# Hybrid decoder layer on eight cores: the projection of the next token tile placed ahead of the retention step of the current one

## The chip, the cores and the metric

The kernel runs on one Trainium2 chip, on all eight of its cores. The cores share nothing while it runs: each one takes one prompt of 2048 tokens and 16 of the 128 decode tokens, and all of them run the same program. The metric is the device time of the slowest core, in microseconds (us). Each core has five engines, each with its own in-order instruction stream: PE (TensorE, matmuls and transposes), ACT (ScalarE), DVE (VectorE), POOL (GpSimd) and SP (SyncE, which only issues DMAs here). Matmul results land in PSUM, which has eight banks, numbered 0 to 7 in the code.

## The reference

One decoder layer: a SwiGLU feed-forward half step, a mixer, and a second feed-forward half step, each with a residual and a layer norm. The mixer runs two branches on the same projected input, and the changed code computes both:

```python
qa, ka, va, qr, kr, vr, gr, ga, gb = split(x @ w_in)
qr, kr = rotary(qr, pos), rotary(kr, pos) * 128 ** -0.5
# branch 1: attention in a window of 128, 8 query heads on 2 key/value heads
p = exp(qa @ ka.T / 8 + bias);  o_attn = (p @ va) / (p.sum() + exp(sink))
# branch 2: retention in chunks of 128 tokens, 4 heads of 128
scores = (qr @ kr.T) * decay_mask
inner  = scores @ vr
cross  = (qr * decay) @ s_prev                     # s_prev: state before this chunk
s      = chunk_decay * s_prev + k_tail.T @ vr      # state after this chunk
r = group_norm(inner + cross) * silu(gr)
y = (sigmoid(ga) * (o_attn @ w_ao) + sigmoid(gb) * (r @ w_ro)) @ w_o
```

The retention state is carried from chunk to chunk, so the 16 chunks of a prompt come one after the other.

## The kernel before

The tokens of a core are worked in two blocks. Block 0 holds tiles 0 to 7 (128 prompt tokens each) and tile 8 (the 16 decode tokens, called the sample tile); block 1 holds eight further prompt tiles. For each block the program runs `ffn_phase`, `mixer_phase`, `ffn_phase`. The mixer has two halves with a barrier between them: the first (called b1 here) makes the attention output `oaT` and the normalised retention output `rgn` of every tile; the second (b2) does the gates and the output projections. The change lies in b1 alone.

b1 has three pieces. `b1_tile(t, "A")` is the projection of one tile: 32 matmuls (L655), 8 for each of four PSUM banks. Bank 0 receives attention k and v (256 columns), bank 1 the retention q, bank 2 the retention k, bank 3 the retention v (512 columns each). After it, ACT copies out v (L662, L676), and DVE and POOL do the rotary step, for q first and then for k: DVE multiplies the bank by a decay column into the tile `qs` (L688), POOL reads `qs` three times (L691, L695, L697) and adds the products into `qh` or `kh` (L699). There is only one `qs`, so DVE's L688 for k waits until POOL has read the one for q.

`b0_all` projects the attention q and k of the whole block, after part A of tile 0. `b1_tile(t, "B")` is everything else of one tile, in this order: attention scores into banks 6 and 7 (L719), DVE scale and bias (L723), ACT exponential (L727), p times v into banks 0 and 3 (L734), division (L614 to L619), transposes of the attention output (L624) and of `qh` and `kh` (L636, banks 4 and 5) with their ACT copies (L628, L639), then retention: k times q into bank 1 (L743), the causal mask on DVE into `scm` (L745), `scm` times v and q times the state into bank 2 (L749, L752), the group norm (`gn_store`: DVE statistics L598 and L600, L601, POOL power L603, DVE normalise L607, which reads bank 2), k times v into bank 5 (L756), and the state update on DVE (L758, L761) and ACT (L764).

The order on each engine is the order in which the Python code calls `S.op`; there is no scheduler behind it. `Sched.op` records for each operation which tokens it reads and writes (`("ps", 2)` is PSUM bank 2), and makes an engine wait on a semaphore where another engine wrote or read the token last. A waiting instruction holds back everything behind it on its engine. While `S.pe_sync` is set, which it is for the sample tile, each PE instruction also waits for the one before it.

The sample tile's part B begins with DMAs that fill buffers laid over the projection weights `w1t`, so they wait for the last L655 of the block.

Of the kernel before, what the change touches and what calls it, by code (L numbers as in the profile page):

```python
# [7 lines left out]
BF16 = mybir.dt.bfloat16  # L8
AF = mybir.ActivationFunctionType
ALU = mybir.AluOpType  # L10
# [266 lines left out]
def build_nc(debug=False, max_stage=99, sub=99):  # L277
# [38 lines left out]
    with es:  # L316
        S = Sched()
        A = Arena(nc, SB_BASE, SB_END)
        ps = es.enter_context(nc.psum_tensor("ps", [128, 8, 512], F32))
# [3 lines left out]
        cst = A.alloc([128, NC1], F32)  # L323
# [5 lines left out]
        Sb = A.alloc([128, 4, 128], BF16)  # L329
# [10 lines left out]
        caus = cst[:, C_CAUS:C_CAUS + 128]  # L340
# [5 lines left out]
        def PS2(b, P=128):  # L346
# [14 lines left out]
             r=["rb", "cst"], w=[("ps", 0)])  # L361
# [165 lines left out]
        def mixer_phase(blk):  # L527
# [16 lines left out]
            qh = A.alloc([128, 4, 128], F32)  # L544
            kh = A.alloc([128, 4, 128], F32)
            khb = A.alloc([128, 4, 128], BF16)
            vrb = A.alloc([128, 4, 128], BF16)
            qhT = A.alloc([128, 4, 128], BF16)
            khT = A.alloc([128, 4, 128], BF16)
            et = [A.alloc([128, 512], F32) for _ in range(2)]  # L550
# [93 lines left out]
                            out=qhT32[:], in_=ps[:, bank, :].rearrange("p (a b) -> p a b", b=128)[:, :, 0:NS]),  # L644
                            r=[("ps", bank)], w=["qhT32"])

            def b1_tile(t, part):
                P, c0 = tile_geom(t)
                gt = blk * 8 + t if t < 8 else 16
                smp = (t == 8)  # L650
# [1 line left out]
                if part == "A":  # L652
                    for bank, (co, n) in enumerate(((512, 256), (768, 512), (1280, 512), (1792, 512))):
                        for kc in range(8):
                            S.op("pe", lambda e, kc=kc, bank=bank, co=co, n=n: e.matmul(  # L655
                                ps[0:P, bank, 0:n], lhsT=hT[:, kc, c0:c0 + P], rhs=w1t[:, kc, co - 512:co - 512 + n],
                                start=(kc == 0), stop=(kc == 7)), r=["w1a" if bank == 0 else "w1r", ("hT", t)], w=[("ps", bank)])
                    if smp and sub < 4.52:
                        return
                    slot = 1 + t  # L660
                    if not (smp and (KX & 1)):
                        S.op("act", lambda e, slot=slot: e.copy(out=vaug[0:P, slot, :, 0:64],  # L662
                                                                in_=ps[0:P, 0, 128:256].rearrange("p (g d) -> p g d", g=2)),
                             r=[("ps", 0)], w=[("vaug", slot)])
                    if (smp and not (KX & 2)) or (blk == 1 and t == 7):
                        S.op("act", lambda e: e.copy(out=kvout[0:P, :], in_=ps[0:P, 0, 0:256]), r=[("ps", 0)], w=["kvout"])
                        if smp and not (KX & 4):
                            S.op("sp", lambda e: e.dma_start(out=kws[:, 127, :], in_=kvout[0:NS, 0:128]), r=["kvout"],
                                 w=["kws_b"], dma="kws_b")
                            S.op("sp", lambda e: e.dma_start(out=vws[:, 127, :], in_=kvout[0:NS, 128:256]), r=["kvout"],  # L670
                                 w=["vws_b"], dma="vws_b")
                        elif not smp:
                            S.op("sp", lambda e: e.dma_start(out=kwp, in_=kvout[:, 0:128]), r=["kvout"], dma="kwp")
                            S.op("sp", lambda e: e.dma_start(out=vwp, in_=kvout[:, 128:256]), r=["kvout"], dma="vwp")
                    if not (smp and (KX & 8)):
                        S.op("act", lambda e: e.copy(out=vrb[0:P].rearrange("p a b -> p (a b)"), in_=ps[0:P, 3, :]),  # L676
                             r=[("ps", 3)], w=["vrb"])
                    if smp and not (KX & 16):
                        S.op("act", lambda e: e.copy(out=vr32[0:NS].rearrange("p a b -> p (a b)"), in_=ps[0:NS, 3, :]),
                             r=[("ps", 3)], w=["vr32"])  # L680
                    if smp and sub < 4.53:
                        return
                    cosv = rot[0:P, gt * 64:(gt + 1) * 64].unsqueeze(1).unsqueeze(1).to_broadcast([P, 4, 2, 64])
                    sinv = rot[0:P, 1088 + gt * 64:1088 + (gt + 1) * 64].unsqueeze(1).to_broadcast([P, 4, 64])
                    nsinv = rot[0:P, 2176 + gt * 64:2176 + (gt + 1) * 64].unsqueeze(1).to_broadcast([P, 4, 64])
                    for which, bank, dcol, dsth in (("q", 1, C_DQ, qh), ("k", 2, C_DK, kh)):
                        dv = cst[0:P, dcol + srow:dcol + srow + 4].unsqueeze(2).to_broadcast([P, 4, 128])
                        S.op("dve", lambda e, bank=bank, dv=dv: e.tensor_tensor(  # L688
                            out=qs[0:P], in0=ps[0:P, bank, :].rearrange("p (a b) -> p a b", b=128), in1=dv, op=ALU.mult),
                            r=[("ps", bank), "cst"], w=["qs"])  # L690
                        S.op("pool", lambda e: e.tensor_tensor(  # L691
                            out=tA[0:P].rearrange("p h (two d) -> p h two d", two=2),
                            in0=qs[0:P].rearrange("p h (two d) -> p h two d", two=2), in1=cosv, op=ALU.mult),
                            r=["qs", "rot"], w=["tA"])
                        S.op("pool", lambda e: e.tensor_tensor(out=tB[0:P, :, 0:64], in0=qs[0:P, :, 64:128], in1=nsinv, op=ALU.mult),  # L695
                             r=["qs", "rot"], w=["tB0"])
                        S.op("pool", lambda e: e.tensor_tensor(out=tB[0:P, :, 64:128], in0=qs[0:P, :, 0:64], in1=sinv, op=ALU.mult),  # L697
                             r=["qs", "rot"], w=["tB1"])
                        S.op("pool", lambda e, dsth=dsth: e.tensor_tensor(out=dsth[0:P], in0=tA[0:P], in1=tB[0:P], op=ALU.add),  # L699
                             r=["tA", "tB0", "tB1"], w=[which + "h"])  # L700
                    if smp and sub < 4.54:
                        return

                    return
                if sub < 2:
                    return
                if not smp:
# [29 lines left out]
                                    r=[("pT", g, kb), ("vaug", vslot), "vaug_ones"], w=[("ps", obank)])  # L737
                    attn_finish(t, P, c0)
                    qk_transposes(t, P, smp)
                    if sub < 3:  # L740
                        return
                    for h in range(4):
                        S.op("pe", lambda e, h=h: e.matmul(ps[:, 1, h * 128:(h + 1) * 128], lhsT=khT[:, h, :], rhs=qhT[:, h, :],  # L743
                                                           start=True, stop=True), r=["khT", "qhT"], w=[("ps", 1)])
                    S.op("dve", lambda e: e.tensor_tensor(  # L745
                        out=scm[:], in0=ps[:, 1, :].rearrange("p (a b) -> p a b", b=128),
                        in1=caus.unsqueeze(1).to_broadcast([128, 4, 128]), op=ALU.mult), r=[("ps", 1), "cst"], w=["scm"])
                    for h in range(4):
                        S.op("pe", lambda e, h=h: e.matmul(ps[:, 2, h * 128:(h + 1) * 128], lhsT=scm[:, h, :], rhs=vrb[:, h, :],  # L749
                                                           start=True, stop=first), r=["scm", "vrb"], w=[("ps", 2)])  # L750
                        if not first:
                            S.op("pe", lambda e, h=h: e.matmul(ps[:, 2, h * 128:(h + 1) * 128], lhsT=qhT[:, h, :], rhs=Sb[:, h, :],  # L752
                                                               start=False, stop=True), r=["qhT", "Sb"], w=[("ps", 2)])
                    gn_store(t, P, [(ps[:, 2, h * 128:(h + 1) * 128], [("ps", 2)]) for h in range(4)])
                    for h in range(4):
                        S.op("pe", lambda e, h=h: e.matmul(ps[:, 5, h * 128:(h + 1) * 128], lhsT=khb[:, h, :], rhs=vrb[:, h, :],  # L756
                                                           start=True, stop=True), r=["khb", "vrb"], w=[("ps", 5)])
                    S.op("dve", lambda e: e.tensor_tensor(out=Sst[:].rearrange("p a b -> p (a b)"), in0=ps[:, 5, :],  # L758
                                                          in1=Sst[:].rearrange("p a b -> p (a b)"), op=ALU.add),
                         r=[("ps", 5), "S"], w=["S"])  # L760
# [99 lines left out]
                        gn_store(t, P, [(ps[0:NS, 4 + h, 0:128], [("ps", 4 + h)]) for h in range(4)])  # L860
                    A.top = A_save

            if sub < 1:
                return
            for t in tiles:
                if t == 8 and (sub < 4.5 or (KX & 32)):
                    continue
                if t > 0 and sub < 4:
                    continue
                S.pe_sync = (t == 8)  # L870
                b1_tile(t, "A")
                S.pe_sync = False
                if t == 0:
                    b0_all()
                    S.pe_sync = False
                S.pe_sync = (t == 8)
                b1_tile(t, "B")
                S.pe_sync = False
            if sub < 6:
                return  # L880
# [143 lines left out]
KX = 0  # L1024
# [49 lines left out]
```

How the kernel before makes its waits and increments, by code:

```python
        def run(engname, eng):  # L225
            for _ in range(pad):
                eng.nop()
            for o in ops:
                if o["eng"] != engname:
                    continue
                for k, v in o["waits"].items():
                    eng.wait_ge(sems[k], v)
                ins = o["fn"](eng)
                if o["dma"] is not None:
                    ins.then_inc(sems[("dma", o["dma"])], 16)
                elif o["need_inc"]:
                    ins.then_inc(sems[("eng", engname)], 1)
```

## Time and profile before

| what | value |
|---|---|
| median of 2 runs | 2694.08 us (2692.82 to 2695.35) |
| profiled execution | 2704.29 us |
| its span, slowest core (core 4) | 2702.7 us |
| spans of the eight cores | 2654.6 to 2702.7 us |
| mean granted TensorE clock, dies 0 and 1 | 0.823 and 0.807 |
| busy share: PE, DVE, POOL, ACT | 69%, 26%, 17%, 15% |
| first half of the mixer, block 0 | about 375 to 885 us of the span |
| first half of the mixer, block 1 | about 1871 to 2109 us of the span |

A busy share is a mean over the whole span. The rows further down are cut to the stretches that the change touches. A timeline row gives the start on the span's clock, how long the group of instructions took, the engine, the line of the program and in brackets the idle time before it with what ended that. The granted clock is given as a fraction of full speed, so 0.50 is 1.2 GHz and 1.00 is 2.4 GHz.

### The profile page before, as it was taken

To read this page: it belongs to the slowest core of one execution; us is meant where nothing else is said; L and a number is where in the kernel's file an instruction comes from. 1 tells how busy PE (TensorE), PEld (TensorE's weight loads), DVE (VectorE), ACT (ScalarE), POOL (GpSimd) and SP (SyncE) were. 2 spreads that over 40 slices of the span, in tenths; PEclk is the share of its full clock that TensorE was granted. 3 is DMA by queue.
4 is the path that set the end of the run, shared out by engine and by line. 5 is a ranking of instruction groups with operands and counts; after the bars stand their busy time and mean duration, and the time that the engine had idled before them with its cause. 6 is when DMAs were issued, how large, how long until landed. Compare 5 with 4: busy or idle time off the path is not lost.

```text
span 2702.7 us, 25506 instructions; the slowest of 8 cores (2654.6 to 2702.7 us)
## 1 busy us (share of the span) xinstructions
PE 1856.3 (69%) x8611; PEld 914.6 (34%) x8718; DVE 695.0 (26%) x1253; ACT 411.1 (15%) x623; POOL 469.4 (17%) x570
## 2 busy tenths in 40 slices
PE   4988865555453467666889678886666277749888
PEld 2554433331221133214554233343333133323333
DVE  0112423440111123311114211133344123321125
ACT  2111112220000122101111111111222011211111
POOL 1221222331111000002220022222233000002210
PEclk8999987765555788858999889997656577879999
DMA  6887120001112700006881378731000710018851
GB/s 125 95 97 99 12 59 1 1 1 24 43 47 59 131 0 0 0 0 84 92 94 44 101 82 92 91 57 33 0 1 3 125 35 1 0 27 90 96 66 57
DMA packets 259460, 139.70 MB, mean 52 GB/s; under 512 B 207896, under 2 KB 231240, under 8 KB 259048
## 3 DMA queue, kind: packets, MB, share of 16 engines
q0 software_dynamic: 231840, 98.06, 30.6%
q1 hardware_dynamic: 27496, 40.02, 4.9%
q8 instruction: 74, 1.21, 0.2%
q14 instruction: 50, 0.41, 0.1%
HBM read 223.02 MB, written 15.16 MB: 88 GB/s over the span
## 4 chain that ended last, share of the span: by engine, by line
DMA 34%; PE 33%; issue 11%; DVE 9%; POOL 6%; ACT 5%; DVEq 0%; POOLq 0%; SPq 0%; another core or an unknown queue 0%; ACTq 0%
DMA sb<-f1u 10%; DMA sb<-f2u 10%; DMA sb<-w_in 9%; PE ps L500 8%; PE ps L940 6%; PE ps L969 3%; PE ps L473 3%; PE ps L655 2%; PE ps L933 2%; DMA sb<-st 2%; PE ps L843 2%; PE ps L575 1%; POOL sb L465 1%; ACT sb L727 1%; POOL sb L456 1%
## 5 line engine op out<-in xcount | busy, mean ns | idle before, releaser
L473 PE MATMUL ps<-sb,sb 128*128 128x352 bf16 (+2 forms) x3490 | 633.9, 341 | 153.2 <-DMA sb<-f2u 72.7
L473 PEld LDWEIGHTS ps<-sb,sb 128*128 128x128 bf16 x3520 | 341.7, 98 | 444.6 <-issue 186.4
L500 PE MATMUL ps<-sb,sb 128*128 128x512 bf16 (+1 forms) x1466 | 343.9, 385 | 30.1 <-DMA sb<-f1d 9.1
L479 DVE TENSOR_TENSOR sb<-sb,ps 128x352 bf16<-128x352 f32 (+2 forms) x220 | 128.6, 584 | 715.7 <-PE ps L473 674.1
L500 PEld LDWEIGHTS ps<-sb,sb 128*128 128x128 bf16 (+1 forms) x1496 | 147.3, 99 | 223.6 <-issue 66.8
L477 ACT ACTIVATE sb<-ps 128x352 f32<-128x352 f32 (+2 forms) x220 | 113.3, 515 | 648.8 <-PE ps L473 626.7
L940 PE MATMUL ps<-sb,sb 128*128 128x512 bf16 (+1 forms) x532 | 158.3, 447 | 58.3 <-DMA sb<-w_in 33.0
L655 PE MATMUL ps<-w1top,sb 128*128 128x512 bf16 (+3 forms) x528 | 151.1, 441 | 40.8 <-DVE sb L607 23.6
L426 POOL TENSOR_TENSOR sb<-sb,sb 128x1 f32<-128x1 f32 (+1 forms) x51 | 28.1, 552 | 842.5 <-DVE sb L424 842.2
L430 ACT ACTIVATE sb<-sb,sb 128x1024 f32<-128x1024 f32 (+1 forms) x51 | 63.2, 1240 | 543.0 <-DVE sb L428 543.0
L456 POOL DMA_DIRECT2D sb<-f1u x88 | 78.5, 893 | 334.6 <-DMA sb<-f1u 270.0
L456 POOL DMA_DIRECT2D sb<-f2u x88 | 78.4, 891 | 283.4 <-DMA sb<-f2u 264.6
L933 PE MATMUL ps<-sb,sb 128*128 128x512 bf16 (+1 forms) x132 | 58.6, 610 | 97.9 <-ACT sb L929 86.7
L417 DVE SCALAR_TENSOR_TENSOR sb<-ps,sb 128x1024 f32<-128x1024 f32 (+1 forms) x51 | 62.3, 1222 | 224.5 <-PE ps L969 120.8
L400 PE MATMUL ps<-sb,sb 128*128 128x128 f32 (+1 forms) x408 | 63.3, 300 | 73.1 <-DVE sb L433 54.4
L940 PEld LDWEIGHTS ps<-sb,sb 128*128 128x128 bf16 (+1 forms) x544 | 58.7, 110 | 161.7 <-issue 134.6
L655 PEld LDWEIGHTS ps<-w1top,sb 128*128 128x128 bf16 (+1 forms) x544 | 63.7, 120 | 121.5 <-issue 94.7
L969 PE MATMUL ps<-sb,sb 128*128 128x512 bf16 (+1 forms) x265 | 74.1, 427 | 23.9 <-ACT sb L964 21.5
L843 PE MATMUL ps<-sb,sb 16*128 16x128 f32 x128 | 48.7, 481 | 51.8 <-POOL sb L837 44.6
L400 PEld LDWEIGHTS ps<-sb,sb 128*128 128x128 f32 (+1 forms) x408 | 53.9, 158 | 87.1 <-issue 83.8
L432 DVE TENSOR_TENSOR sb<-sb,sb 128x1024 f32<-128x1024 f32 (+1 forms) x51 | 62.4, 1224 | 74.3 <-ACT sb L430 74.3
L943 ACT ACTIVATE sb<-ps 128x1024 f32<-128x1024 f32 (+1 forms) x34 | 34.8, 1023 | 270.2 <-PE ps L940 270.2
(129 smaller groups left out, 1565.7 us busy)
## 6 DMA issues: line engine op xcount, KB each, us to landing
sb<-f1u POOLq DMA_DIRECT2D x88, 256.0 KB, 5.8
sb<-f2u POOLq DMA_DIRECT2D x88, 256.0 KB, 5.8
sb<-f1d POOLq DMA_DIRECT2D x44, 256.0 KB, 5.5
sb<-f2d POOLq DMA_DIRECT2D x44, 256.0 KB, 5.4
sb<-xp SPq DMA_DIRECT2D x16, 512.0 KB, 8.9
sb<-w_in POOLq DMA_DIRECT2D x4, 2048.0 KB, 44.6
yp<-sb SPq DMA_DIRECT2D x16, 512.0 KB, 2.7
w1top<-w_in POOLq DMA_DIRECT2D x2, 3072.0 KB, 21.5
```

The lines of the kernel that those rows point to most:

```text
L400: S.op("pe", lambda e, kc=kc: e.transpose(out=ps[:, pbank + kc // 4, (kc % 4) * 128:(kc % 4) * 128 + P], in_=h_tok[0:P, t, kc * 128:(kc + ...
L430: S.op("act", lambda e: e.activation(out=h, in_=h, func=AF.Identity, scale=mv[0:P, 0, 3:4], bias=mv[0:P, 0, 4:5]), r=[tk, ("h", t)], w=[(" ...
L456: S.op("pool", lambda e, half=half: e.dma_start(out=wup[j % 3][:, :, half, :], in_=wu_v[:, :, half, j, :]), w=[("wup", j % 3)], dma=("wup" ...
L473: S.op("pe", lambda e, kc=kc, half=half, bank=bank, j=j, c0=c0, n=n: e.matmul(ps[:, bank, 0:n], lhsT=wup[j % 3][:, kc, half, :], rhs=hT[:, ...
L477: S.op("act", lambda e, bg=bg, n=n, sgt=sgt: e.activation(out=sgt[:, 0:n], in_=ps[:, bg, 0:n], func=AF.Silu), r=[("ps", bg)], w=[sgk])
L479: S.op("dve", lambda e, bu=bu, n=n, sgt=sgt, j=j, c0=c0: e.tensor_tensor(out=actT[:, j, c0:c0 + n], in0=sgt[:, 0:n], in1=ps[:, bu, 0:n], o ...
L500: S.op("pe", lambda e, j=j, dh=dh, pb=pb, P=P, c0=c0: e.matmul(ps[0:P, pb + dh, :], lhsT=actT[:, j, c0:c0 + P], rhs=wdn[:, j, dh * 512:(dh ...
L655: S.op("pe", lambda e, kc=kc, bank=bank, co=co, n=n: e.matmul(ps[0:P, bank, 0:n], lhsT=hT[:, kc, c0:c0 + P], rhs=w1t[:, kc, co - 512:co - ...
L843: S.op("pe", lambda e, h=h, ub=ub, i2=i2: e.matmul(ps[:, ub, h * 128:(h + 1) * 128], lhsT=kh[0:NS, h, :], rhs=Vm[i2][0:NS, h, :], start=Tr ...
L933: S.op("pe", lambda e, c=c, dh=dh: e.matmul(ps[0:P, 4 + dh, :], lhsT=rT[:, c, 0:P], rhs=wro[:, c, dh * 512:(dh + 1) * 512], start=(c == 0) ...
L940: S.op("pe", lambda e, kc=kc, dh=dh, goff=goff: e.matmul(ps[0:P, 6 + dh, :], lhsT=hT[:, kc, c0:c0 + P], rhs=w2[:, kc, goff + dh * 512:goff ...
L969: S.op("pe", lambda e, kc=kc, dh=dh: e.matmul(ps[0:P, 4 + dh, :], lhsT=mT[:, kc, 0:P], rhs=wo[:, kc, dh * 512:(dh + 1) * 512], start=(kc = ...
```

## The change

Part A of the next tile is called from inside part B of the current one, between the `qh`/`kh` transposes and the first retention matmul. The retention results move from banks 1 and 2 to banks 6 and 7, since banks 0 to 3 now hold the next tile's projection, and the retention v (`vrb`) gets a second buffer. Some early returns for debugging go too. Line numbers rise by 1 to 5 in these parts.

```diff
-            vrb = A.alloc([128, 4, 128], BF16)
+            vrb2 = [A.alloc([128, 4, 128], BF16) for _ in range(2)]
...
-            def b1_tile(t, part):
+            def b1_tile(t, part, nxt=None):
...
                     attn_finish(t, P, c0)
                     qk_transposes(t, P, smp)
-                    if sub < 3:
-                        return
+                    if nxt is not None:
+                        save = S.pe_sync
+                        S.pe_sync = save or (nxt == 8)
+                        b1_tile(nxt, "A")
+                        S.pe_sync = save
+                    vrb = vrb2[t % 2]
                     for h in range(4):
-                        S.op("pe", lambda e, h=h: e.matmul(ps[:, 1, h * 128:(h + 1) * 128], lhsT=khT[:, h, :], rhs=qhT[:, h, :],
-                                                           start=True, stop=True), r=["khT", "qhT"], w=[("ps", 1)])
+                        S.op("pe", lambda e, h=h: e.matmul(ps[:, 6, h * 128:(h + 1) * 128], lhsT=khT[:, h, :], rhs=qhT[:, h, :],
+                                                           start=True, stop=True), r=["khT", "qhT"], w=[("ps", 6)])
...
-                    gn_store(t, P, [(ps[:, 2, h * 128:(h + 1) * 128], [("ps", 2)]) for h in range(4)])
+                    gn_store(t, P, [(ps[:, 7, h * 128:(h + 1) * 128], [("ps", 7)]) for h in range(4)])
...
-            for t in tiles:
...
-                b1_tile(t, "A")
-                S.pe_sync = False
-                if t == 0:
-                    b0_all()
-                    S.pe_sync = False
-                S.pe_sync = (t == 8)
-                b1_tile(t, "B")
+            tl1 = [t for t in tiles if not (t == 8 and (KX & 32))]
+            b1_tile(tl1[0], "A")
+            b0_all()
+            S.pe_sync = False
+            for i, t in enumerate(tl1):
+                S.pe_sync = (t == 8)
+                b1_tile(t, "B", tl1[i + 1] if i + 1 < len(tl1) else None)
                 S.pe_sync = False
```

On PE, between the attention of one prompt tile and that of the next, the order before is this (sb_81 and sb_82 are `qh` and `kh`, sb_44 is the transposed hidden state, sb_83 is `khb`):

```order
L636 MATMUL ps<-sb_45,sb_81 128x128 x4
L636 MATMUL ps<-sb_45,sb_82 128x128 x4
L743 MATMUL ps<-sb_85,sb_86 128x128 x4
L749 MATMUL ps<-sb_84,sb_91 128x128
L752 MATMUL ps<-sb_51,sb_85 128x128
```

```order
L756 MATMUL ps<-sb_84,sb_83 128x128 x4
L655 MATMUL ps<-w1top,sb_44 128x256 x8
L655 MATMUL ps<-w1top,sb_44 128x512 x24
L719 MATMUL ps<-sb_75,sb_76 128x512 x2
```

The same place on PE in the changed program, cut in the same way:

```order
L636 MATMUL ps<-sb_45,sb_81 128x128 x4
L636 MATMUL ps<-sb_45,sb_82 128x128 x4
L655 MATMUL ps<-w1top,sb_44 128x256 x8
L655 MATMUL ps<-w1top,sb_44 128x512 x24
L748 MATMUL ps<-sb_86,sb_87 128x128 x4
L754 MATMUL ps<-sb_85,sb_92 128x128
L757 MATMUL ps<-sb_51,sb_86 128x128
```

```order
L761 MATMUL ps<-sb_85,sb_83 128x128 x4
L720 MATMUL ps<-sb_75,sb_76 128x512 x2
```

The 32 projection matmuls have moved from behind the retention matmuls to ahead of them. On DVE the same stretch reads, before, from the division of the attention output (L619) to the next tile's scale and bias (L723):

```order
L619 TENSOR_TENSOR sb_92<-ps,sb_93 128x256
L745 TENSOR_TENSOR sb_91<-ps,sb_45 128x512
L598 BN_STATS sb_55<-ps 128x6 x4
L600 BN_AGGR sb_57<-sb_55 128x2 x4
L601 TENSOR_SCALAR sb_57<-sb_57 128x4
L607 TENSOR_SCALAR sb_73<-ps,sb_57 128x128 x4
L758 TENSOR_TENSOR sb_50<-ps,sb_50 128x512
L761 TENSOR_TENSOR sb_50<-sb_50,sb_45 128x512
L688 TENSOR_TENSOR sb_78<-ps,sb_45 128x512 x2
L723 SCALAR_TENSOR_TENSOR sb_87<-ps,sb_47 128x512
```

And in the changed program (the mask is now L750, the state update L763 and L766, the rotary multiplies L689, the scale and bias L724):

```order
L619 TENSOR_TENSOR sb_93<-ps,sb_94 128x256
L689 TENSOR_TENSOR sb_78<-ps,sb_45 128x512 x2
L750 TENSOR_TENSOR sb_92<-ps,sb_45 128x512
L598 BN_STATS sb_55<-ps 128x6 x4
L600 BN_AGGR sb_57<-sb_55 128x2 x4
L601 TENSOR_SCALAR sb_57<-sb_57 128x4
L607 TENSOR_SCALAR sb_73<-ps,sb_57 128x128 x4
L763 TENSOR_TENSOR sb_50<-ps,sb_50 128x512
L766 TENSOR_TENSOR sb_50<-sb_50,sb_45 128x512
L724 SCALAR_TENSOR_TENSOR sb_88<-ps,sb_47 128x512
```

The two rotary multiplies of the next tile have moved from behind the state update to ahead of the mask. POOL's eight rotary instructions likewise now stand ahead of the group norm's power (L603).

## Rows read from the trace of the kernel before

**Rows 1.** Windows: three stretches; PE, PEld, DVE, ACT, POOL busy, then granted clock.

```profile
417.28:599.29 182.01, 108.06 (x549) 58.88 (x557) 76.50 (x196) 42.85 (x78) 61.77 (x63) 0.71 0.00 1
1913.00:2095.82 182.82, 115.76 (x554) 60.65 (x559) 76.62 (x196) 42.70 (x79) 61.77 (x63) 0.64 0.01 1
```

**Rows 2.** Waits from 417 to 600 us: total us, times, longest.

```profile
DVE sb L688 <- POOL sb L697: 20.6, 7, 2.9
PE ps L655 <- DVE sb L607: 12.4, 7, 2.6
```

**Rows 3.** Timeline of PE, one tile of block 0.

```profile
546.84 1.94 PE L636 MATMUL ps<-sb,sb 128*128 128x128 f32 x8 [0.82 <-ACT sb L628]
...
551.18 0.26 PE L749 MATMUL ps<-sb,sb 128*128 128x128 bf16 x1 [0.94 <-DVE sb L745]
...
552.42 1.91 PE L655 MATMUL ps<-w1top,sb 128*128 128x256 bf16 x8
554.55 2.21 PE L655 MATMUL ps<-w1top,sb 128*128 128x512 bf16 x7 [0.22 <-issue]
558.60 3.61 PE L655 MATMUL ps<-w1top,sb 128*128 128x512 bf16 x16 [1.84 <-DVE sb L607]
...
573.26 1.94 PE L636 MATMUL ps<-sb,sb 128*128 128x128 f32 x8 [0.82 <-ACT sb L628]
```

**Rows 4.** Timeline of DVE, the same tile and the start of the one before.

```profile
538.25 1.28 DVE L723 SCALAR_TENSOR_TENSOR sb<-ps,sb 128x512 f32<-128x512 f32 x2
...
550.35 0.69 DVE L745 TENSOR_TENSOR sb<-ps,sb 128x512 bf16<-128x512 f32 x1 [5.13 <-PE ps L743]
...
555.05 0.17 DVE L601 TENSOR_SCALAR sb<-sb 128x4 f32<-128x4 f32 x1
556.49 1.96 DVE L607 TENSOR_SCALAR sb<-ps,sb 128x128 f32<-128x128 f32 x4 [1.27 <-POOL sb L603]
...
559.77 0.68 DVE L688 TENSOR_TENSOR sb<-ps,sb 128x512 f32<-128x512 f32 x1
563.39 0.69 DVE L688 TENSOR_TENSOR sb<-ps,sb 128x512 f32<-128x512 f32 x1 [2.94 <-POOL sb L697]
564.00 1.28 DVE L723 SCALAR_TENSOR_TENSOR sb<-ps,sb 128x512 f32<-128x512 f32 x2
```

**Rows 5.** Timeline of POOL, the same tile.

```profile
555.36 1.02 POOL L603 TENSOR_TENSOR sb<-sb,sb 128x4 f32<-128x4 f32 x1 [12.04 <-DVE sb L601]
560.66 1.27 POOL L691 TENSOR_TENSOR sb<-sb,sb 128x512 f32<-128x512 f32 x1 [4.27 <-DVE sb L688]
...
567.79 1.27 POOL L699 TENSOR_TENSOR sb<-sb,sb 128x512 f32<-128x512 f32 x1 [0.27 <-PE ps L719]
```

**Rows 6.** Timeline: first and last L636 of the prompt tiles, both blocks.

```profile
417.28 1.94 PE L636 MATMUL ps<-sb,sb 128*128 128x128 f32 x8 [0.82 <-ACT sb L628]
...
599.29 1.94 PE L636 MATMUL ps<-sb,sb 128*128 128x128 f32 x8 [0.82 <-ACT sb L628]
...
1912.71 1.94 PE L636 MATMUL ps<-sb,sb 128*128 128x128 f32 x8 [0.82 <-ACT sb L628]
...
2095.82 1.94 PE L636 MATMUL ps<-sb,sb 128*128 128x128 f32 x8 [0.82 <-ACT sb L628]
```

**Rows 7.** Timeline: projection of tile 0 and its first rotary multiply.

```profile
375.17 1.86 PE L655 MATMUL ps<-w1top,sb 128*128 128x256 bf16 x8 [1.14 <-ACT sb L403]
...
379.48 0.69 DVE L688 TENSOR_TENSOR sb<-ps,sb 128x512 f32<-128x512 f32 x1 [4.67 <-PE ps L655]
```

**Rows 8.** Timelines of PE and SP: the sample tile's projection and what follows.

```profile
605.22 0.37 PE L655 MATMUL ps<-w1top,sb 128*16 128x256 bf16 x1
...
627.09 0.82 SPq L781 DMA_DIRECT2D sb<-kws  x1
...
633.70 0.45 PE L790 MATMUL ps<-sb,sb 128*128 128x128 f32 x1 [6.75 <-DMA sb<-kws]
```

More of the change, by code:

```diff
@@ L675, in b1_tile @@
                     if not (smp and (KX & 8)):
+                        vrb = vrb2[t % 2]
                         S.op("act", lambda e: e.copy(out=vrb[0:P].rearrange("p a b -> p (a b)"), in_=ps[0:P, 3, :]),
-                             r=[("ps", 3)], w=["vrb"])
+                             r=[("ps", 3)], w=[("vrb", t % 2)])
                     if smp and not (KX & 16):
@@ L739, in b1_tile @@
                     qk_transposes(t, P, smp)
-                    if sub < 3:
-                        return
+                    if nxt is not None:
[3 more added lines that the diff above has]
+                        S.pe_sync = save
+                    vrb = vrb2[t % 2]
                     for h in range(4):
-                        S.op("pe", lambda e, h=h: e.matmul(ps[:, 1, h * 128:(h + 1) * 128], lhsT=khT[:, h, :], rhs=qhT[:, h, :],
-                                                           start=True, stop=True), r=["khT", "qhT"], w=[("ps", 1)])
+                        S.op("pe", lambda e, h=h: e.matmul(ps[:, 6, h * 128:(h + 1) * 128], lhsT=khT[:, h, :], rhs=qhT[:, h, :],
+                                                           start=True, stop=True), r=["khT", "qhT"], w=[("ps", 6)])
@@ L745, in b1_tile @@
                     S.op("dve", lambda e: e.tensor_tensor(
-                        out=scm[:], in0=ps[:, 1, :].rearrange("p (a b) -> p a b", b=128),
-                        in1=caus.unsqueeze(1).to_broadcast([128, 4, 128]), op=ALU.mult), r=[("ps", 1), "cst"], w=["scm"])
+                        out=scm[:], in0=ps[:, 6, :].rearrange("p (a b) -> p a b", b=128),
+                        in1=caus.unsqueeze(1).to_broadcast([128, 4, 128]), op=ALU.mult), r=[("ps", 6), "cst"], w=["scm"])
                     for h in range(4):
-                        S.op("pe", lambda e, h=h: e.matmul(ps[:, 2, h * 128:(h + 1) * 128], lhsT=scm[:, h, :], rhs=vrb[:, h, :],
-                                                           start=True, stop=first), r=["scm", "vrb"], w=[("ps", 2)])
+                        S.op("pe", lambda e, h=h: e.matmul(ps[:, 7, h * 128:(h + 1) * 128], lhsT=scm[:, h, :], rhs=vrb[:, h, :],
+                                                           start=True, stop=first), r=["scm", ("vrb", t % 2)], w=[("ps", 7)])
@@ L751, in b1_tile @@
                         if not first:
-                            S.op("pe", lambda e, h=h: e.matmul(ps[:, 2, h * 128:(h + 1) * 128], lhsT=qhT[:, h, :], rhs=Sb[:, h, :],
-                                                               start=False, stop=True), r=["qhT", "Sb"], w=[("ps", 2)])
-                    gn_store(t, P, [(ps[:, 2, h * 128:(h + 1) * 128], [("ps", 2)]) for h in range(4)])
+                            S.op("pe", lambda e, h=h: e.matmul(ps[:, 7, h * 128:(h + 1) * 128], lhsT=qhT[:, h, :], rhs=Sb[:, h, :],
+                                                               start=False, stop=True), r=["qhT", "Sb"], w=[("ps", 7)])
@@ L755, in b1_tile @@
+                    gn_store(t, P, [(ps[:, 7, h * 128:(h + 1) * 128], [("ps", 7)]) for h in range(4)])
                     for h in range(4):
                         S.op("pe", lambda e, h=h: e.matmul(ps[:, 5, h * 128:(h + 1) * 128], lhsT=khb[:, h, :], rhs=vrb[:, h, :],
-                                                           start=True, stop=True), r=["khb", "vrb"], w=[("ps", 5)])
+                                                           start=True, stop=True), r=["khb", ("vrb", t % 2)], w=[("ps", 5)])
@@ L861, in b1_tile @@
                     A.top = A_save
-            if sub < 1:
-                return
-            for t in tiles:
[L866 to L869, printed above, removed]
-                S.pe_sync = (t == 8)
-                b1_tile(t, "A")
-                S.pe_sync = False
-                if t == 0:
-                    b0_all()
-                    S.pe_sync = False
-                S.pe_sync = (t == 8)
-                b1_tile(t, "B")
+            tl1 = [t for t in tiles if not (t == 8 and (KX & 32))]
[3 more added lines that the diff above has]
+            for i, t in enumerate(tl1):
+                S.pe_sync = (t == 8)
+                b1_tile(t, "B", tl1[i + 1] if i + 1 < len(tl1) else None)
                 S.pe_sync = False
```

## The prediction, as written before the result was known

> **What bounds the kernel now.** The page's span in slices shows where the mixer's first half lies; I cut windows to its prompt tiles. In both blocks no engine is near full: in 182 us PE is busy for 108 to 116, DVE for 77, POOL for 62, ACT for 43, and the DMA engines stand still [rows 1]. So the tiles are bound by a chain that hops between engines, and the next view to read is the timeline of one tile, to follow that chain. I count a tile from its first L636 (the transposes of `qh` and `kh`) to the next tile's, 546.84 to 573.26, 26.4 us [rows 3].
>
> The reader is to follow it like this. From L636 to the start of the retention product L749 it takes 4.3 us (551.18). From there DVE does the statistics and L601, waits for POOL's power, does L607 and the state update, and only then, in its order, L688 for the next tile's q at 559.77, 8.6 us after L749 [rows 3, 4]. L688 for k follows 3.62 us later, at 563.39, because POOL must have read `qs` first; the first L723 follows 0.61 us after that [rows 4]. That wait of DVE for POOL is there in all 7 prompt tiles of the stretch, 20.6 us in all [rows 2]. From L723 through exponentials, p times v and the division to the next L636 it takes 9.26 us here, and 8.59 us one tile before (538.25 to 546.84) [rows 3, 4].
>
> Where is the projection in this? It starts at 552.42, runs beside the group norm, and its last 16 matmuls wait for L607 to free bank 2 and run from 558.60 to 562.2 [rows 3], while DVE and POOL do the rotary step of q (559.77 to 563.39). DVE never waited for PE there. So in this tile the projection is already covered, and the 12.4 us that PE stood waiting for L607 over 7 tiles [rows 2] cost little. The loop is: attention, L636, retention, group norm and state, rotary of q, attention.
>
> **The change, part by part.** The mean tile of the two blocks is the base: (599.29 - 417.28) / 7 = 26.0 us and (2095.82 - 1912.71) / 7 = 26.2 us; the 14 steps take 365.1 us [rows 6].
>
> Now I walk the new tile from its first L636, at 0. The transposes take 1.9 us [rows 3]. The projection follows at once, since its banks were freed by the division. DVE's first rotary multiply needs banks 0 and 1, that is half of the projection. In tile 0, where DVE was idle, it came 4.3 us after the projection's start (375.17 to 379.48) [rows 7]; the 15 matmuls of 552.42 to 556.76 give the same [rows 3]. So L689 for q starts at 6.2. For k it starts 3.62 us later, at 9.8, whatever PE does, since it waits for POOL. The mask L750 now stands behind it in DVE's order, and starts 0.6 us later, at 10.4. The retention scores that it needs come right after the projection: 6.2 us plus 3.6 us for the last 16 projection matmuls [rows 3], some 0.5 us more for their own four, so about 10.3: just in time. L754 follows 0.83 us after the mask (550.35 to 551.18) [rows 3, 4], at 11.3. From L749 to the end of the state update were 8.6 us, so L724 of the next tile could start at 19.9. POOL has now the rotary step ahead of the power: from L688 for q to the end of `kh` were 569.06 - 559.77 = 9.3 us [rows 4, 5], so it is free at 15.5, while L601 is done at 11.3 + 4.0 = 15.3 (551.18 to 555.22). That costs 0.2 us: 20.1. Then the attention stretch to the next L636, 8.6 to 9.3 us; I take 9.0. **The new tile is 29.1 us.**
>
> Put differently: the retention product starts 7.0 us later after L636 (11.3 against 4.3), and what this buys is that the 4.2 us of rotary multiplies and their wait for POOL (559.77 to 564.00) no longer stand between state update and attention. The net is about 2.8 us lost, and 0.2 us for POOL. With 14 steps (projections of tiles 1 to 7 in each block): 14 x 29.1 = 407.4, less 365.1, is **+42 us**.
>
> *The bank change.* The scores of the next tile need banks 6 and 7. Bank 6 is free after the mask. Bank 7 is read by L607 until about 18.6 on my clock (16.6 + 1.96), so the second score matmul waits on PE for some 5 us; but its reader, the second L724, cannot run before 20.7. Cost zero, covered by DVE's state update. What it does is leave PE idle, which bears on its clock.
>
> *The clock.* Granted clock in these stretches is 0.71 and 0.64 [rows 1], so PE changes between its two levels within tiles. In the rows the first 15 projection matmuls after a stretch full of gaps took 4.3 us and the last 16 took 3.61, the full-speed time of 512 columns each [rows 3]. Ends for the two banks: at full speed half of 3.61 and half of that again, 2.7 us, so 1.6 us earlier than I take; at half speed throughout, 1.91 and 3.6, 5.5 us, 1.2 us later. I take the 4.3, which two rows show. The Trainium skill, page "TensorE: Matmul & The Clock Gate", section "HAM oscillation — how this bites in real kernels", says that PE which waits between short bursts falls back to the low clock and pays for warming up again each time. By that rule the new idle time ahead of the attention matmuls would put every attention stretch at its longer value, 9.3, which makes the sum 4 us larger; the trace agrees in kind, with a granted clock of 0.71 and 0.64 in these gap-ridden stretches [rows 1].
>
> *The sample tile.* Its projection began at 605.22, 5.9 us after tile 7's L636 at 599.29; now it begins after 1.9. Its end releases the DMA of the cached keys (issued at 627.09, PE resumes at 633.70) [rows 8]. So everything of tile 8 comes 4.0 us sooner, and tile 7's retention, some 9 us of it, fits beside the wait for that DMA and the value DMAs behind it. **-4 us**.
>
> *The rest.* The second `vrb` costs nothing, the ACT copies only change places beside an engine that is busy for 43 of 182 us [rows 1]. Tile 7 of block 1 has no next tile, its tail is the same as before.
>
> Sum: +42 - 4 = **+38 us** on the profiled execution of 2704.29 us (span 2702.7). It lies 10 us above the median of the runs; the step is the same for both, so I forecast 2694 + 38 = 2732 us, 1.4% slower. A measurement of this kernel can tell about 2% (54 us) from no change.
>
> **Rivals.**
> A, *the clock comes up early*. Transposes, projection and retention are now one run of PE work without a gap, so the half of the projection that counts could run at full speed: rotary at 4.6 instead of 6.2, attention at its shorter 8.6. Tile: 18.5 + 8.6 = 27.1; 14 x 27.1 = 379.4, +14, less 4: +10, 2704 us. For it: that run is longer than before. Against: attention, just ahead, is full of gaps. This is the most that the clock can give, and still no gain.
> B, *the clock stays low through the whole projection*. Then PE, not DVE, sets the mask: 1.9 + 1.9 + 3 x 3.6 + 0.6 = 15.2 instead of 10.4, attention 9.3: tile 34.2, 14 x 34.2 = 479, +114, less 4: about 2804 us. It decides from the point where the second half of the projection takes over 4 us. Against: in the row 558.60 the last 16 ran at full speed after 4 to 5 us of dense work.
> C, *PE was the bound, and its wait goes away* (the other sign). The projection's last half, held by L607 until 558.60, no longer waits; over 14 steps that is twice 12.4 us [rows 2], and the 4 us of tile 8: -29, 2665 us. It needs PE, not DVE and POOL, to end last before L723. For it: in block 1 the clock is lower (0.64 against 0.71) and a tile 0.2 us longer, so PE comes close to the end of the chain there. Against: DVE's wait for POOL in every tile [rows 2].
> D, *the move does nothing* for the loop: the later retention is made up by an attention that starts sooner, tiles stay at 26.1, and only the 4 us stay: 2690 us. It would need 3 us of slack in group norm and state that the rows do not show.
>
> **How the numbers follow.** My forecast 0.65, with its own range of 2714 (two thirds of the way to the fast clock) to 2752 (DVE released 1.2 us later, 14 x 1.2 = 17). A 0.12, B 0.10, C 0.07, D 0.06. The range of 8 in 10 reaches from A to a little above the forecast's own end: 2702 to 2758. Above 54 us more (2748) lie B and a tenth of the whole from the upper end of the forecast: slower 0.20. C is 1.1% and would be told as no change; for faster by over 2% there is no case that gives it: 0.01. Within 2%: 0.79.
>
> **What would show it.** Right: L636 to L636 is 29 us; DVE's mask starts right after L689 for k, about 10.4 us after L636, and L689 for k waits for POOL; POOL's power starts right behind its last rotary instruction; PE has an idle stretch of about 5 us between the two score matmuls of a tile, ended by L607; the DMA of the cached keys starts about 24 us after tile 7's L636 (it was 27.8). Wrong: the mask waits for PE (B), a rotary multiply at 4.6 us (A), a tile of 26 us or less (C, D), or a change outside the two stretches.

## The result, and the profile after

| | before | after |
|---|---|---|
| median of all runs | 2695.8 us (10 runs) | 2753.2 us (11 runs) |
| ratio | 1 | 1.0178, 95% interval 1.0141 to 1.0216 |
| profiled execution | 2704.29 us | 2733.86 us |
| mean span of the eight cores in it | 2682.8 us | 2714.3 us |
| mean span of the eight cores, all executions with a granted clock of 0.81 or more on every core (before: those taken beside the experiments) | 2681.3 us (12) | 2719.7 us (6) |
| mean tile, L636 to L636, 8 cores, block 0 and 1 | 26.02 and 26.06 us | 28.96 and 28.97 us |

The change made the kernel slower, by 1.8% (48 us; interval 38 to 58), where 38 us were forecast and the range ended at 2758. In half of the twelve executions of the changed kernel one die showed a clock of 0.79 or less, and two of these are in the ratio, so the cleaner figure is the median of the other six, 2736.9 us, 41 us or 1.5% above before.

The first view is again windows, here of core 2, from the first to the last L636 of each block. Columns: PE, weight load, DVE, ACT and POOL busy, granted clock, DMA.

```profile
416.80:620.77 203.97, 104.03 (x549) 57.44 (x557) 79.97 (x196) 43.02 (x78) 61.69 (x63) 0.68 0.00 1
1926.22:2129.21 202.99, 103.81 (x554) 57.34 (x561) 80.78 (x196) 43.30 (x79) 61.71 (x63) 0.68 0.00 1
```

The same work takes 204 and 203 us instead of 182 and 183 [rows 1, 6], and PE is busy for less of it. So nothing was added; a chain became longer. One tile of block 0 and the start of the next, on PE (start, length, instructions, idle before and its releaser):

```profile
562.28 1.94 PE L636 MATMUL ps<-sb,sb 128*128 128x128 f32 x8 [0.82 <-ACT sb L628]
564.01 7.18 PE L655 MATMUL ps<-w1top,sb 128*128 128x256 bf16 x31
571.04 0.39 PE L748 MATMUL ps<-sb,sb 128*128 128x128 bf16 x4
572.92 0.22 PE L754 MATMUL ps<-sb,sb 128*128 128x128 bf16 x1 [1.50 <-DVE sb L750]
...
573.69 0.39 PE L720 MATMUL ps<-sb,sb 64*128 64x512 bf16 x1
580.57 0.58 PE L720 MATMUL ps<-sb,sb 64*128 64x512 bf16 x1 [6.50 <-DVE sb L607]
...
591.00 1.94 PE L636 MATMUL ps<-sb,sb 128*128 128x128 f32 x8 [0.82 <-ACT sb L628]
592.73 1.91 PE L655 MATMUL ps<-w1top,sb 128*128 128x256 bf16 x8
594.87 6.04 PE L655 MATMUL ps<-w1top,sb 128*128 128x512 bf16 x23 [0.22 <-issue]
```

The projection (L655) no longer waits for L607 half way, as it did in all seven tiles before [rows 2, 3]. But L754, the retention product, starts 10.6 us after L636, where L749 came after 4.3. And PE then stands 6.5 us between the two score matmuls. DVE and POOL in the same tile:

```profile
567.85 0.69 DVE L689 TENSOR_TENSOR sb<-ps,sb 128x512 f32<-128x512 f32 x1 [7.20 <-PE ps L655]
571.49 0.69 DVE L689 TENSOR_TENSOR sb<-ps,sb 128x512 f32<-128x512 f32 x1 [2.95 <-PE ps L748]
572.10 0.68 DVE L750 TENSOR_TENSOR sb<-ps,sb 128x512 bf16<-128x512 f32 x1
...
575.25 1.04 DVE L600 BATCH_NORM_AGGREGATE sb<-sb 128x2 f32<-128x6 f32 x4
576.39 0.79 DVE L601 TENSOR_SCALAR sb<-sb 128x4 f32<-128x4 f32 x1
578.46 1.97 DVE L607 TENSOR_SCALAR sb<-ps,sb 128x128 f32<-128x128 f32 x4 [1.27 <-POOL sb L603]
...
581.73 1.28 DVE L724 SCALAR_TENSOR_TENSOR sb<-ps,sb 128x512 f32<-128x512 f32 x2
```

```profile
574.91 0.72 POOL L698 TENSOR_TENSOR sb<-sb,sb 128x256 f32<-128x256 f32 x1
575.89 1.26 POOL L700 TENSOR_TENSOR sb<-sb,sb 128x512 f32<-128x512 f32 x1 [0.27 <-POOL sb L698]
577.33 1.02 POOL L603 TENSOR_TENSOR sb<-sb,sb 128x4 f32<-128x4 f32 x1 [0.17 <-DVE sb L601]
```

The 3.62 us between the two rotary multiplies [rows 4] are here 3.64 (567.85 to 571.49), now ahead of the mask L750 instead of behind the state update. POOL's power (L603) starts right behind its last rotary instruction (L700 ends at 577.15). The releaser of the second L689 is given as PE L748, which is not a condition of it. It waits for POOL: the last of the three POOL instructions that read `qs` ends at 571.39, and in the run with two buffers below the wait is gone.

The mean over all 112 steps from tile to tile (eight cores, both blocks), in us from L636, the last row a length; runs 1 and 4 are described below:

| | before | changed | run 1 | run 4 |
|---|---|---|---|---|
| retention scores done on PE | 3.4 | 9.6 | 9.4 | 9.5 |
| mask starts on DVE | 3.5 | 10.2 | 9.5 | 9.6 |
| power L603 starts on POOL | 8.5 | 15.5 | 14.2 | 15.2 |
| scale and bias of the next tile | 17.2 | 19.9 | 22.8 | 19.6 |
| attention, from there to the next L636 | 8.86 | 9.07 | 9.04 | 9.05 |

### The profile page after: what moved, and what is told of

The parts are those of the page before. It is cut to its first block, busy times and chain, and to the rows that moved or that the text cites. A ratio compares the mean times of both kernels' runs of the same rounds, so it can differ in the third digit from the quotient of the medians.

```text
span 2732.2 us, 25494 instructions; the slowest of 8 cores (2693.4 to 2732.2 us)
## 1 busy us (share of the span) xinstructions
PE 1825.1 (67%) x8611; PEld 904.5 (33%) x8718; DVE 703.0 (26%) x1253; ACT 411.6 (15%) x623; POOL 469.4 (17%) x570
## 4 chain that ended last, share of the span: by engine, by line
DMA 33%; PE 33%; issue 11%; DVE 10%; POOL 6%; ACT 5%; DVEq 1%; POOLq 0%; SPq 0%; ACTq 0%
DMA sb<-f2u 10%; DMA sb<-w_in 9%; DMA sb<-f1u 9%; PE ps L500 8%; PE ps L937 5%; PE ps L473 4%; PE ps L655 3%; PE ps L966 3%; PE ps L930 2%; DMA sb<-st 2%; PE ps L848 2%; POOL sb L465 1%; ACT sb L728 1%; PE ps L575 1%; PE ps L636 1%
## 5 line engine op out<-in xcount | busy, mean ns | idle before, releaser
L500 PE MATMUL ps<-sb,sb 128*128 128x512 bf16 (+1 forms) x1466 | 346.5, 387 | 29.0 <-DMA sb<-f1d 8.1
L937 PE MATMUL ps<-sb,sb 128*128 128x512 bf16 (+1 forms) x532 | 151.7, 433 | 58.1 <-DMA sb<-w_in 32.9
L655 PE MATMUL ps<-w1top,sb 128*128 128x512 bf16 (+3 forms) x528 | 138.3, 418 | 15.7 <-DMA sb<-w_in 7.3
L930 PE MATMUL ps<-sb,sb 128*128 128x512 bf16 (+1 forms) x132 | 58.4, 608 | 99.2 <-ACT sb L926 87.4
L692 POOL TENSOR_TENSOR sb<-sb,sb 128x512 f32<-128x512 f32 (+1 forms) x34 | 43.0, 1266 | 349.9 <-DVE sb L689 316.9
L720 PE MATMUL ps<-sb,sb 64*128 64x512 bf16 x62 | 30.5, 542 | 92.9 <-DVE sb L607 91.5
L655 PEld LDWEIGHTS ps<-w1top,sb 128*128 128x128 bf16 (+1 forms) x544 | 63.2, 116 | 86.2 <-issue 42.1
L966 PE MATMUL ps<-sb,sb 128*128 128x512 bf16 (+1 forms) x265 | 72.0, 417 | 23.8 <-ACT sb L961 21.4
```

The costliest lines, as they stand in the source:

```text
L500: S.op("pe", lambda e, j=j, dh=dh, pb=pb, P=P, c0=c0: e.matmul(ps[0:P, pb + dh, :], lhsT=actT[:, j, c0:c0 + P], rhs=wdn[:, j, dh * 512:(dh ...
L930: S.op("pe", lambda e, c=c, dh=dh: e.matmul(ps[0:P, 4 + dh, :], lhsT=rT[:, c, 0:P], rhs=wro[:, c, dh * 512:(dh + 1) * 512], start=(c == 0) ...
L937: S.op("pe", lambda e, kc=kc, dh=dh, goff=goff: e.matmul(ps[0:P, 6 + dh, :], lhsT=hT[:, kc, c0:c0 + P], rhs=w2[:, kc, goff + dh * 512:goff ...
L966: S.op("pe", lambda e, kc=kc, dh=dh: e.matmul(ps[0:P, 4 + dh, :], lhsT=mT[:, kc, 0:P], rhs=wo[:, kc, dh * 512:(dh + 1) * 512], start=(kc = ...
```

## The experiments

Seven kernels, each against the kernel before on the same chip. The edits are shown cut and, for the banks and the second `qs`, in short form. Tile lengths are L636 to L636, mean over the eight cores of the profiled execution, in block 0 and block 1. Gains and losses over 14 tile steps are against 26.02 and 26.06 us.

**1. Only the projection ahead, the rotary step back in its old place.**

```diff
                         b1_tile(nxt, "A")            # projection, v copies
...
+                    if nxt is not None:              # behind the state update
+                        b1_tile(nxt, "R")            # rotary multiplies and POOL
```

> The changed kernel, but only the projection matmuls and the ACT copies of the next tile stay ahead of the retention step; the rotary multiplies (DVE, POOL) go back behind the state update. Theory 1 (the loop is serial, and what costs is that the retention product stands behind the projection on PE, 7 us later): the mask still starts some 10.4 us after L636, and the 4.2 us of rotary come back between state update and attention, so a tile takes 20 + 4.2 + 9.0 = 33 us, 14 x (33.1 - 26.1) - 4 = +94 us over before, about 2790 us. Rival (what costs is the rotary step and POOL's work ahead of the mask and of the power): a tile goes back to about 26 us, about 2690 to 2700 us.

Measured: ratio 1.0302 (1.0268 to 1.0336), median 2784.2 us; tile 31.84 and 31.86 us. So 14 x 5.8 = 81 us slower over the tiles. Giving the rotary step its old place back does not repair the change, it adds 2.9 us a tile to it. Tile 8 brings 8 us more instead of the -4 us expected: its key transposes do start 30.4 us after tile 7's L636, but POOL issues the DMA of the cached values (L793) behind tile 8's rotary step, 43.1 us after that L636 instead of 30.9 (core 0 here, core 2 of the changed kernel). On DVE (same columns as above):

```profile
554.70 0.69 DVE L752 TENSOR_TENSOR sb<-ps,sb 128x512 bf16<-128x512 f32 x1 [11.03 <-PE ps L750]
...
560.44 1.96 DVE L607 TENSOR_SCALAR sb<-ps,sb 128x128 f32<-128x128 f32 x4 [1.27 <-POOL sb L603]
...
563.71 0.68 DVE L691 TENSOR_TENSOR sb<-ps,sb 128x512 f32<-128x512 f32 x1
567.33 0.69 DVE L691 TENSOR_TENSOR sb<-ps,sb 128x512 f32<-128x512 f32 x1 [2.93 <-POOL sb L700]
567.94 1.28 DVE L726 SCALAR_TENSOR_TENSOR sb<-ps,sb 128x512 f32<-128x512 f32 x2
```

The mask (L752) waits 11.0 us for PE, with nothing of DVE or POOL ahead of it: the place of the projection on PE alone makes 6.0 of the 6.7 us by which the mask is later in the changed kernel (table above). The rest, 0.7 us, and another 0.6 us at the power are the rotary step's; it gives back 4.2 us further on. The rival falls. The expected 33.1 was 1.2 us too long: retention products at full clock let the statistics start 0.7 us after the first of them, not 1.1, and the mask was at 9.4 us after L636 instead of 10.4 (545.29 to 554.70).

**2. Only the banks.** Order as before, retention in banks 6 and 7.

```diff
-ps[:, 1, ...]  ("ps", 1)      # retention scores
-ps[:, 2, ...]  ("ps", 2)      # retention output
+ps[:, 6, ...]  ("ps", 6)
+ps[:, 7, ...]  ("ps", 7)
```

> The kernel before with one part of the change: retention scores in bank 6, retention output in bank 7, order unchanged. Theory 1 (DVE and POOL set the loop, not PE): the wait of the projection's last 16 matmuls for L607 disappears, PE waits for L607 at the second score matmul instead or not at all, a tile stays at 26.0 us, time 2690 to 2697 us. Rival C (PE was the bound): 1.7 us less a tile, about 2671 us.

Measured: ratio 1.0008 (0.9987 to 1.0030); tile 26.17 and 26.20. The wait for L607 is gone from L655, and nothing is gained. PE ends the projection sooner and waits that much longer further on (idle 4.94 us instead of some 2.9 ahead of the first L734):

```profile
505.82 0.60 PE L719 MATMUL ps<-sb,sb 64*128 64x512 bf16 x2
511.36 0.19 PE L734 MATMUL ps<-sb,sb 128*128 128x65 bf16 x1 [4.94 <-ACT sb L727]
```

Rival C, PE as the bound, is out for the kernel before. The tile is even 0.15 us longer; see the clock below.

**3. Only a second `qs`**, in the kernel before.

```diff
-qs = A.alloc([128, 4, 128], F32)
+qs2 = [A.alloc([128, 4, 128], F32) for _ in range(2)]   # q uses one, k the other
```

> The kernel before with two qs buffers, so that DVE's rotary multiply for k does not wait for POOL. Theory 1: DVE could start L723 2.9 us sooner, but the scores come only at the end of the projection, which waits for L607 on bank 2, so the tile shrinks by 1.3 us to 24.7 and the time by 18 us to about 2677 us. Rival (PE alone sets the loop): 26.0 us a tile, no change.

Measured: ratio 0.9901 (0.9861 to 0.9940), median 2678.6; tile 24.84 and 24.87, against 24.7 expected. With that wait gone PE is the next to be late, through the wait of its last 16 projection matmuls for L607:

```profile
547.86 5.29 PE L655 MATMUL ps<-w1top,sb 128*128 128x512 bf16 x16 [2.06 <-DVE sb L607]
```

**4. The changed kernel with a second `qs`.** The same edit as in 3.

> The changed kernel with two qs buffers. Theory 1 (retention stands behind the projection on PE, and the mask's two conditions, PE and DVE, come at the same moment): the multiply for k moves to about 8 us after L636, the mask stays at 10.3, POOL ends where it did; tile 28.8 to 29.0 us, time within 4 us of the changed kernel, about 2732 to 2737 us. Rival (what costs is DVE's wait for POOL ahead of the mask): 2.9 us less a tile, about 2695 us.

Measured: ratio 1.0078 (1.0048 to 1.0108), median 2720.8; tile 28.66 and 28.68, 0.3 us less than the changed kernel. The tile is just below the 28.8 to 29.0 expected, and the rival's 2.9 us are not there. The mask did not stay at 10.3: it starts 9.6 us after L636 on average, 0.6 us sooner than in the changed kernel, since PE had its scores ready that much ahead of DVE. What holds the tile is to be seen on DVE and POOL:

```profile
561.61 0.69 DVE L690 TENSOR_TENSOR sb<-ps,sb 128x512 f32<-128x512 f32 x1 [1.04 <-PE ps L655]
563.56 0.69 DVE L751 TENSOR_TENSOR sb<-ps,sb 128x512 bf16<-128x512 f32 x1 [1.26 <-PE ps L749]
...
567.86 0.17 DVE L601 TENSOR_SCALAR sb<-sb 128x4 f32<-128x4 f32 x1
570.25 1.96 DVE L607 TENSOR_SCALAR sb<-ps,sb 128x128 f32<-128x128 f32 x4 [2.22 <-POOL sb L603]
```

```profile
567.91 1.26 POOL L701 TENSOR_TENSOR sb<-sb,sb 128x512 f32<-128x512 f32 x1 [0.27 <-POOL sb L699]
569.13 1.02 POOL L603 TENSOR_TENSOR sb<-sb,sb 128x4 f32<-128x4 f32 x1
```

The multiply for k is early now (561.61) and the mask waits for PE (563.56). What DVE wins there, POOL takes: L601 is done at 568.03, but the power starts at 569.13, behind the rotary instructions. L607 waits 2.22 us instead of 1.27.

The time came lower than the expected 2732, by more than the 14 x 0.3 = 4 us of the tiles. Another 3.3 us lie ahead of the first tile step: from the first L655 of block 0 to its first L636 are 38.9 us on average in the changed kernel (35.9 to 42.8) and 35.5 (34.8 to 36.3) here. There POOL's first rotary instruction waits for the DMA of the rotary table (9.5 us on core 2 of the changed kernel), DVE waits for POOL with the multiply for k, and PE waits for DVE's copies behind that. The rows of that core:

```profile
389.79 0.69 DVE L689 TENSOR_TENSOR sb<-ps,sb 128x512 f32<-128x512 f32 x1 [9.84 <-POOL sb L698]
391.06 12.82 PE L575 MATMUL ps<-sb,sb 128*128 128x352 bf16 x72 [4.92 <-DVE sb L588]
```

Together these are 7.4 of the 8.1 us by which the mean span of the profiled execution fell (2714.3 to 2706.2).

**5. Banks and second `qs` together**, order as before.

> The kernel before, order unchanged, with retention in banks 6 and 7 and two qs buffers. Theory 1: with neither the projection waiting for L607 nor DVE for POOL, the next L723 follows the state update after two rotary multiplies, 1.3 us, instead of 4.2: tile 23.2 to 23.5 us, 14 x 2.8 = 39 us less than before, about 2658 us; each of the two alone gave 0 and 18. Rival (the projection is then the bound, since at the lower clock it ends late): tile about 24.5, about 2674 us.

Measured: ratio 0.9851 (0.9815 to 0.9887), median 2652.5; tile 23.04 and 23.10. 14 x 3.0 = 42 us less. The tile is a little shorter than the 23.2 to 23.5 expected, and the projection is not the bound. Each edit alone gave 0.15 us more and 1.2 us less a tile; together they give 3.0 less, since each takes away the wait that the other left.

**6. Only the sample tile ahead.**

```diff
-                    if nxt is not None:
+                    if nxt == 8:
...
+                if nx is not None and nx != 8:
+                    b1_tile(nx, "A")
```

> The changed kernel, but only tile 8's projection is placed ahead of tile 7's retention; the prompt tiles keep the old order (with banks 6 and 7). Theory 1: prompt tiles 26.0 to 26.2 us as in the kernel before, and from tile 7's L636 to the first transpose of the cached keys 30.4 us instead of 34.4; time 2690 us, 4 below before, less than one look can tell. Rival (that part of the move costs too, since tile 7's group norm now runs beside the key transposes and their copies): the 34.4 us stay.

One execution alone, of 2715.6 us, with a granted clock of 0.79 on cores 0 to 3 and 0.82 on the others: it can't tell 4 us, but the profile of core 4 can:

```profile
589.55 1.94 PE L636 MATMUL ps<-sb,sb 128*128 128x128 f32 x8 [0.82 <-ACT sb L628]
620.08 0.45 PE L795 MATMUL ps<-sb,sb 128*128 128x128 f32 x1 [3.71 <-DMA sb<-kws]
```

From tile 7's L636 to the key transposes are 30.5 us, where they were 34.4 (599.29 to 633.70) [rows 6, 8]. The prompt tiles are back at 26.2 and 26.3 us, with the banks and the two `vrb` of the changed kernel: so these are not what made its tiles long.

**7. The sample tile ahead, and a second `qs`.** Edits 3 and 6.

> The sample-only kernel with two qs buffers: all that theory 1 says is worth keeping. Tile 23.2 to 23.5 us as in the run with banks and qs, and 30.4 us from tile 7's L636 to the key transposes: 39 + 4 = 43 us less than before, about 2653 us. Rival as there: about 2670 us.

Measured: ratio 0.9805 (0.9784 to 0.9826), median 2643.5 us; tile 23.04 and 23.13; on core 0 the key transposes start 30.4 us after tile 7's L636. The tiles, tile 8 and the first stretch of block 0 (39.6 us before, 35.3 here) explain 42 + 4 + 4 = 50 us, within the 47 to 58 that the interval gives; 43 us were expected. It beats both kernels. It differs from run 4 only in where part A of the prompt tiles stands, and its tile is 5.6 us shorter (28.7 to 23.1). One tile on DVE:

```profile
536.71 1.97 DVE L607 TENSOR_SCALAR sb<-ps,sb 128x128 f32<-128x128 f32 x4 [1.27 <-POOL sb L603]
...
539.38 0.69 DVE L767 TENSOR_TENSOR sb<-sb,sb 128x512 f32<-128x512 f32 x1
539.99 1.28 DVE L690 TENSOR_TENSOR sb<-ps,sb 128x512 f32<-128x512 f32 x2
541.19 1.28 DVE L725 SCALAR_TENSOR_TENSOR sb<-ps,sb 128x512 f32<-128x512 f32 x2
```

Both rotary multiplies follow the state update at once, and L725 comes 1.2 us after the first of them, where it was 4.23 (559.77 to 564.00) [rows 4].

## Why the prediction was right

**The loop.** That the tile is a serial chain over PE, DVE and POOL, with the projection already beside it, held. Run 2 shows that PE was not the bound, run 1 that the place of the projection on PE is what costs, and runs 4 and 7 that nothing but the place of part A makes the tile long.

**The tile.** Forecast 29.1 us, measured 28.96. The mean steps: mask 10.4 forecast and 10.2 measured, L754 11.3 and 11.1, L724 20.1 and 19.9, attention 9.0 and 9.1. The steps in the two tiles shown (28.7 and 29.8 us long), from L636: first rotary multiply 6.2 forecast, 5.6 and 6.6 measured; mask 10.4, 9.8 and 10.8; L754 11.3, 10.6 and 11.6; L724 20.1, 19.5 and 20.8; attention 9.0, 9.3 and 9.0. The spread is the clock: in the first tile the projection took 7.2 us at a mean granted clock of 0.86, in the second 8.2 us at 0.76; it began at the lower level and rose within the projection in both. Rival A needed the higher level from the start, B the lower one to the end; it was neither. The first rotary multiply was never before 5.15 us, against A's 4.6.

**Two sizes inside were off and cancelled.** The retention products ran at full clock (1.00 at 572.92, where it was 0.50 at 551.18 before), which gave back about 0.4 us between L754 and the statistics. POOL cost more than the 0.2 us: L601 could have ended at 576.56 (start 576.39 plus its usual 0.17) and the power have started at 576.70 instead of 577.33, 0.63 us; on average it is 0.56. That the tile came within 0.15 us of the forecast is in part luck. "Just in time" was not quite so either: PE had the scores ready at 9.6 us, 0.7 us before the mask, so in the changed kernel DVE's order, and behind it POOL's, hold the tile, with PE close behind.

**The banks.** Cost zero held for the wait itself: 6.5 us of PE idle instead of 5, hidden behind DVE. Not free was what it did to the clock. The attention stretch, from the first L723 (L724) to L636, over the 112 tiles is 8.86 us on average before (8.59 to 9.27), 9.07 after (8.98 to 9.28) and 9.06 in run 2: the short form no longer occurs. The granted clock in it is 0.64 on average before and 0.71 where it is shortest, 0.53 in run 2, and 0.50 in every one of the 112 tiles of the changed kernel. I had 9.0 in the sum. The Trainium skill, "TensorE: Matmul & The Clock Gate", section "HAM oscillation — how this bites in real kernels", says that idle stretches between bursts bring the low clock back; the trace agrees, and 0.2 us a tile, 3 us in all, is its price here. The size that the prediction drew from that rule, 9.3 us in every tile, did not come: 72 of the 112 stretches are at 9.0.

**Tile 8.** -4 forecast; from L636 to the key transposes were 30.4 us on core 2 (620.77 to 651.20), -4.0. The DMA of the cached keys was issued 23.9 us after L636, 24 forecast.

**The sum.** 7 x 2.94 + 7 x 2.91 - 4.0 = +37 us from the profiled execution, against +38 forecast. The eight spans there grew by only 31.5 us on average, but these are single executions: over the twelve and six in the table at the top the mean span grew by 38.3 us, and the median of the six is 41 above before. So the tiles and tile 8 account for nearly all of it.

## What to carry to other kernels

Before moving work ahead to fill an engine's gaps, find the loop-carried chain, the steps that one tile must finish before the next can. Here PE stood idle for about 40% of the tile and yet was not late, and of the 7.5 us of independent matmuls put in front of the carried step 5.8 came out as a longer tile (run 1). In this kernel the independent work did best behind the last PE instruction of the chain (runs 5 and 7), and no run gained by moving a prompt tile's part A ahead. Count each moved piece at both its places, though: with the projection ahead, the rotary step cost 1.3 us ahead of mask and power and gave back 4.2 behind the state update, so moving it along was right (run 1 against the changed kernel). And look for the wait on a single scratch buffer: a second `qs` and two free banks gave 1.5% together, where `qs` alone gave 1.0% and the banks alone nothing.

## What the runs showed of the hardware

DVE's L601, a `tensor_scalar` on 128x4 in SBUF, takes 0.17 us when POOL is idle [rows 4]. In the changed kernel it took 0.79 us (576.39 to 577.18) and ended just when POOL's L700 did (575.89 + 1.26 = 577.15); in the tile before, 0.44 us (548.30 to 548.74) as L700 ended at 548.72. The same is so in all 112 tiles of the changed kernel in which L700 ran at the time: L601 took 0.4 to 0.8 us and ended 0.03 us after it. In the tile of run 4 shown above it started in the gap between two POOL instructions and took 0.17 again; in nine tiles of run 4 it started just behind POOL's instruction, took 1.17 to 1.28 us and ended 0.03 us after that. The two rows of the tile before:

```profile
548.30 0.44 DVE L601 TENSOR_SCALAR sb<-sb 128x4 f32<-128x4 f32 x1 [0.46 <-DVE sb L600]
```

```profile
547.46 1.26 POOL L700 TENSOR_TENSOR sb<-sb,sb 128x512 f32<-128x512 f32 x1 [0.27 <-POOL sb L698]
```

The Trainium skill, "GPSIMD Engine Reference", section "8. Key points", says that POOL shares its SBUF interfaces with VectorE and contends with DVE instructions in a 2-port mode or with two SBUF inputs. The trace agrees in that the small instruction is over only when POOL's is; which mode it ran in no run shows. Here it cost nothing of its own, since the power that follows needed POOL anyway.
